# Down projection of a ConvFFN: plain float32 with two stationary column halves, in place of split weights

### Which function is being tuned?

```python
def conv_ffn(h, w_up, conv_w, conv_b, w_down):
    S = h.shape[1]
    u = h @ w_up
    up = jnp.pad(u, ((0, 0), (CONV_WIDTH - 1, 0), (0, 0)))
    c = conv_b
    for j in range(CONV_WIDTH):
        c = c + conv_w[j] * up[:, j:j + S]
    gate, val = jnp.split(c, 2, axis=-1)
    return (jax.nn.gelu(gate, approximate=False) * val) @ w_down

...
    x = x + rms_norm(merged @ w_out[l], post_mix_norm[l])
    h = rms_norm(x, pre_ffn_norm[l])
    x = x + rms_norm(conv_ffn(h, w_up[l], conv_w[l], conv_b[l], w_down[l]), post_ffn_norm[l])
```

### What was edited?

Down units are no longer split: no w_hi, no w_lo, and no a_hi/a_split copies of the activations. The down product uses a_raw and the raw weights as plain float32. The stationary operand of channel half f is 64 columns wide and writes PSUM rows 64f to 64f+63, and the two halves follow each other in the program. a_raw gets four buffers, with the wait on the down unit four pairs earlier moved to VectorE.

```diff
 def whole_weights(n):
-    return UNITS[n][0] == "U" and UNITS[n][1] % 2 == 1
+    return UNITS[n][0] == "D" or UNITS[n][0] == "U" and UNITS[n][1] % 2 == 1
...
-DOWN_AFTER = {n + 2: u for n, u in UP_AFTER.items()}
...
-        a_raw = [place(f"a_raw{i}", [P, 2, OWN], F32, hg_at + 2 * KB + 512 * i) for i in range(2)]
-        a_hl = [place(f"a_hl{i}", [P, 2, 2 * OWN], F32R, hg_at + 3 * KB + KB * i) for i in range(DOWN_LAG)]
+        a_raw = [place(f"a_raw{i}", [P, 2, OWN], F32, hg_at + 2 * KB + 512 * i) for i in range(DOWN_LAG)]
...
-                if n in DOWN_AFTER:
-                    u = DOWN_AFTER[n]
-                    act.wait_ge(a_ready, 2 * u + 2)
-                    if u >= DOWN_LAG:
-                        act.wait_ge(unit_done, done(AT["D", u - DOWN_LAG]))
-                    tell(act.activation(a_hl[u % DOWN_LAG][:, :, 0:OWN], a_raw[u % 2][:, :, :], ACT.Copy), a_hi)
...
                     dve.wait_ge(gelu_done, u + 1)
+                    if u >= DOWN_LAG:
+                        dve.wait_ge(unit_done, done(AT["D", u - DOWN_LAG]))
                     for j in range(2):
...
-                if n in DOWN_AFTER:
-                    u = DOWN_AFTER[n]
-                    dve.wait_ge(a_hi, u + 1)
-                    tell(dve.tensor_tensor(a_hl[u % DOWN_LAG][:, :, OWN:], a_raw[u % 2][:, :, :], a_hl[u % DOWN_LAG][:, :, 0:OWN].bitcast(F32),
-                                           ALU.subtract), a_split)
...
                 split_weights(n)
-                pe.wait_ge(a_split, i + 1)
+                pe.wait_ge(a_ready, 2 * i + 2)
+                w = raw[SLOT[n]][:, :].rearrange("p (f c) -> p f c", f=2)
                 for half in range(2):
                     for f in range(2):
-                        a = a_hl[i % DOWN_LAG][:, f, :]
-                        opens, closes = i == 0 and f == 0, i == PAIRS - 1 and f == 1
-                        hi, lo = weights(n, 2, f, slice(512 * half, 512 * half + 512))
-                        if opens:
-                            pe.matmul(ps[:, 6 + half, :], a, hi, start=True, stop=False, skip_group_check=True)
-                        ins = pe.matmul(ps[0:OWN, 6 + half, :], a[:, 0:OWN], lo, start=False, stop=False, skip_group_check=True)
-                        if not opens:
-                            ins = pe.matmul(ps[:, 6 + half, :], a, hi, start=False, stop=closes, skip_group_check=True)
+                        ins = pe.matmul(ps[OWN * f:OWN * (f + 1), 6 + half, :], a_raw[i % DOWN_LAG][:, f, :],
+                                        w[:, f, 512 * half:512 * half + 512], start=i == 0, stop=i == PAIRS - 1)
```

More of the change, by code:

```diff
@@ L407, in build @@
             sem("wo_sq"), sem("h2_ready"), sem("x2_ready"), sem("x2_sq"), sem("h2t_done"), sem("h2_hi"), sem("h2_split"), sem("rs2_ready"))
-        ut_done, conv_done, gelu_done, a_ready, a_hi, a_split = (
-            sem("ut_done"), sem("conv_done"), sem("gelu_done"), sem("a_ready"), sem("a_hi"), sem("a_split"))
+        ut_done, conv_done, gelu_done, a_ready = sem("ut_done"), sem("conv_done"), sem("gelu_done"), sem("a_ready")
         half_done, both_ready = sem("half_done"), [sem("both_ready_act"), sem("both_ready_dve")]
@@ L952, in _ @@
                     dve.wait_ge(gelu_done, u + 1)
+                    if u >= DOWN_LAG:
+                        dve.wait_ge(unit_done, done(AT["D", u - DOWN_LAG]))
                     for j in range(2):
                         b = 4 * u + 2 + j
-                        tell(dve.scalar_tensor_tensor(a_raw[u % 2][:, j, :], cv[u % 2][:, 2 + j, :], conv[:, 3, b:b + 1],
+                        tell(dve.scalar_tensor_tensor(a_raw[u % DOWN_LAG][:, j, :], cv[u % 2][:, 2 + j, :], conv[:, 3, b:b + 1],
                                                       ge[u % 2][:, j, :], ALU.add, ALU.mult), a_ready)
```

### Where does the old version spend its time?

The page is one execution under the profiler, slowest core; times in us unless marked ns, Lnnn a source line. Parts: engine busy times, 40 slices in busy tenths (PEclk is TensorE's granted clock), DMA queues, the critical chain, the costliest instruction groups (busy, mean ns, idle before and its releaser), DMA issues.

```text
span 426.2 us, 5292 instructions; the slowest of 8 cores (414.3 to 426.2 us)
## 1 busy us (share of the span) xinstructions
PE 382.0 (90%) x2066; PEld 279.6 (66%) x2066; DVE 280.6 (66%) x347; ACT 191.4 (45%) x196; POOL 9.4 (2%) x14
## 2 busy tenths in 40 slices
PE   0879999999999599999998889999669999999973
PEld 0558899788699578699978557665334444554541
DVE  3673998462621056743576876978865799989983
ACT  3760243720410141323453876445535467775831
POOL 0030100000000000000000000000000000000000
PEclk9988899999998979999999969999898999999987
DMA  8960122932427852343376566769999999999600
GB/s 155 335 251 2 40 72 89 291 98 75 136 95 240 169 160 98 118 178 101 115 258 221 175 226 230 249 195 283 327 344 343 349 338 352 344 329 315 242 0 25
DMA packets 15692, 84.83 MB, mean 199 GB/s; under 512 B 1660, under 2 KB 4860, under 8 KB 6196
## 3 DMA queue, kind: packets, MB, share of 16 engines
q1 hardware_dynamic: 11936, 81.46, 57.6%
q10 hardware_dynamic: 3732, 3.04, 3.3%
HBM read 84.22 MB, written 0.28 MB: 198 GB/s over the span
## 4 chain that ended last, share of the span: by engine, by line
PE 73%; DVE 11%; DMA 6%; ACT 5%; ACTq 4%; issue 1%; SPq 1%; DVEq 0%
PE ps L993 18%; PE ps L994 17%; PE ps L995 17%; PE ps L1113 8%; DVE w_lo L693 4%; ACTq L573 4%; DMA x_raw<-in_xT 3%; DMA raw<-in_stream 3%; ACT w_hi L516 2%; PE ps L1264 2%; PE ps L1137 1%; PE ps L1139 1%; PE ps L1188 1%; PE ps L1147 1%; DVE x_sum L714 1%
## 5 line engine op out<-in xcount | busy, mean ns | idle before, releaser
L693 DVE TENSOR_TENSOR w_lo<-raw,w_hi 128x2048 fp32r<-128x2048 f32 (+1 forms) x64 | 145.6, 2276 | 45.5 <-ACT w_hi L516 43.6
L516 ACT ACTIVATE w_hi<-raw 128x2048 fp32r<-128x2048 f32 x63 | 120.7, 1916 | 79.5 <-PE ps L995 40.3
L993 PE MATMUL ps<-xw_hi,w_hi 128*128 128x512 f32 (+1 forms) x128 | 51.0, 398 | 19.5 <-DVE w_lo L705 11.9
L993 PE MATMUL ps<-w_hi,act_hi 128*66 128x512 f32 x132 | 56.7, 429 | 1.7 <-DVE act_lo L910 1.7
L993 PE MATMUL ps<-w_hi,xw_hi 128*128 128x256 f32 (+2 forms) x160 | 53.7, 336 | 0.9 <-ACT sl L609 0.9
L995 PE MATMUL ps<-w_hi,act_lo 128*66 128x512 f32 x132 | 54.0, 409 | 0.0
L994 PE MATMUL ps<-w_lo,act_hi 128*66 128x512 f32 x132 | 53.9, 409 | 0.0
L995 PE MATMUL ps<-w_hi,xw_lo 128*128 128x256 f32 (+2 forms) x160 | 53.2, 332 | 0.0
L994 PE MATMUL ps<-w_lo,xw_hi 128*128 128x256 f32 (+2 forms) x160 | 53.1, 332 | 0.0
L994 PE MATMUL ps<-xw_lo,w_hi 128*128 128x512 f32 (+1 forms) x128 | 49.6, 387 | 0.0
L995 PE MATMUL ps<-xw_hi,w_lo 128*128 128x512 f32 (+1 forms) x128 | 49.2, 384 | 0.0
(11 more groups left out here) (187 smaller groups left out, 394.7 us busy)
## 6 DMA issues: line engine op xcount, KB each, us to landing
raw<-in_stream SPq DMA_DIRECT2D x74, 1024.0 KB, 12.2
x_raw<-in_xT SPq DMA_DIRECT2D x4, 512.0 KB, 11.1
raw<-in_stream SPq DMA_DIRECT2D x2, 512.0 KB, 9.7
table<-lines_scratch ACTq DMA_DIRECT2D x8, 128.0 KB, 12.1
table<-lines_scratch ACTq DMA_DIRECT2D x4, 194.0 KB, 12.2
con<-in_consts SPq DMA_DIRECT2D x1, 338.5 KB, 15.0
w_post<-in_post ACTq DMA_DIRECT2D x1, 264.0 KB
w_pre<-in_pre ACTq DMA_DIRECT2D x1, 264.0 KB
```

The lines of the kernel that those rows point to most:

```text
L516: tell(act.activation(w_hi[HI[n]][:, :], raw[SLOT[n]][:, :], ACT.Copy), hi_done)
L693: tell(dve.tensor_tensor(w_lo[SLOT[n]][:, cols], raw[SLOT[n]][:, cols], w_hi[HI[n]][:, cols].bitcast(F32), ALU.subtract), lo_done)
L993: pe.matmul(dst, w[0], m[0], start=first and i == 0, stop=False)
```

### How fast was the old version?

| | |
|---|---|
| measured time, median of 3 | 428.56 us (428.47 to 431.52) |
| span of the profiled execution, slowest core | 426.2 us |
| spans of the 8 cores | 414.3 to 426.2 us |
| TensorE busy | 382.0 us (90%) |
| VectorE busy | 280.6 us (66%) |
| ScalarE busy | 191.4 us (45%) |
| w_lo on VectorE (L693), one | 2.276 us, 64 of them |
| w_hi on ScalarE (L516), one | 1.916 us, 63 of them |
| a 1024 KB weight load, issue to landing | 12.2 us |

### What did the forecast say?

TensorE was taken to set the pace of the up and down pairs from 320 us to about 403 us. Gains of 5.1 us at the end and 0.6 us for D0 to D5, together 5.7 us, gave 423.0 us, range 419.5 to 430.

### Did it help?

Run time went down by 1.3%.

The changed kernel took 424.84 us (median of 4 runs, 424.18 to 449.37), the kernel before 429.5 us beside it (median of 4 runs). The ratio is 0.9868, with a 95% interval of 0.9825 to 0.991: faster by 1.3%.

What follows compares the result with a forecast made beforehand.

Steps and rivals of the forecast that it cites:

- Whether two column halves run at once: In each new down unit on TensorE, both column halves work at once, so its matmuls cost 1.72 us, not 3.43 us.
- the 442 us that the prediction named for that case: Column halves do not overlap, each down unit costs 3.43 us, kernel 442 us; slower by over 1% had chance 0.18.
- The end of the program: Without splits the last convolution starts at about 405.3 us and D6 to D10 run back to back: 5.1 us gained.
- The half pace of the last but one down unit: Before the change, TensorE idles 2.49 us before D9, then runs it at half pace; no separate size given.
- The interleaved down units: D0 to D5, between up units on TensorE: 1.72 us each instead of 1.85 us, counted as 6 x 0.1 = 0.6 us gain.

### Why was the prediction right, and the step of it that failed?

**The outcome.** The time went from 429.5 to 424.84 us, ratio 0.9868. The main cause is that VectorE and ScalarE no longer split the last down weights. Before, VectorE did two subtractions of 2.3 us each ahead of the last convolution, which started at 408.75 us though its transposes were issued at 404.90 us, and a third one at 411.37 us, between that convolution and the last product of the activations. The last activations came at 415.1 us and the last down unit waited for them. With only the last four down units freed of splits the kernel took 422.14 us (ratio 0.9861), the whole gain. With only the seven earlier ones freed it took 429.32 us (1.001). With the new matmuls in place and all the splits still done it took 428.71 us (1.0027), and when from that kernel the weights' splits alone were taken away, 425.47 us (0.9898). How the loss divides over the single subtractions was not taken apart.

**Whether two column halves run at once: right.** The prediction took it from the attention scores, where 32 plain float32 matmuls on eight tiles started within about 0.9 us. In the changed kernel the eight records of a down unit span 1.94 us; with both halves put in the same 64 columns they span 3.65 us, and the kernel takes 443.02 us, close to the 442 us that the prediction named for that case. The Trainium skill, TensorEngine Tiling (Array Packing), section Key Properties, says that different tiles can load weights and multiply in parallel. The traces agree, with 1.94 us against 3.65 us.

**The end of the program: right in its mechanism.** The prediction expected the end to become 5.1 us shorter, because the last convolution starts earlier and the down units then run without a wait. Measured from the start of the last odd up unit to the fold, the slowest cores of the two profiled executions went from 17.48 us to 12.81 us, 4.67 us less. The five down units and the transposes were put at 9.0 us from the end of that up unit; they took 9.4 us (413.66 - 400.85 less the up unit's 3.43 us), because the new down matmuls have a cost where they begin and end, which the sum lacked. Over all eight cores the end became 4.7 to 6.3 us shorter, 5.6 us on average: every core has 12.81 us after the change, but four had 19.06 to 19.07 us before.

**The half pace of the last but one down unit: it cost next to nothing; that of the last one did cost.** The prediction listed the first among what goes away and did not name the second. On four cores of the kernel with the new matmuls and all the old splits the last but one down unit ran at the full clock, on four mostly at the lower one, and the end was 17.29 to 17.41 us on all of them, for the last unit waited for its activations anyway (1.8 us on the first four, 0.2 to 0.6 us on the others). In the kernel before, the last down unit itself took 3.45 us at the lower clock (granted clock 0.50) on core 0, and 1.86 us on the slowest core, with the same start. That is the 1.6 us by which four of the eight cores had the longer end.

**The interleaved down units: the step that failed.** The prediction counted 0.1 us of gain for each of six (1.72 us in place of 1.85 us), 0.6 us in all; its own figures make 0.13 us each, 0.8 us. In fact a round of up and down units went from 8.29 to 8.47 us, and six of them from 49.77 to 50.80 us, so they cost 1.0 us. The four matmuls do take 1.72 us: four down units in a row span 7.09 us, of which 0.2 us is the overhang of the last record. What was missed lies at the borders. The parts of a round sum to 8.17 us (2.77 us for the even up unit, 0.25 us for the transposes, 3.43 us, 1.72 us), so 0.30 us go in passing from the up unit to the down unit and back. With the matmuls in one column half the round is 10.20 us against a sum of 9.88 us, the same 0.3 us, so they are no price of running side by side. With the new matmuls and all the old splits the round is 8.47 us as well, so they are no price of the missing splits. Before, the parts sum to 8.30 us and the round is 8.29 us: nothing is lost. The kernel that has the new form only in the last four units keeps the old round of 8.29 us and gains as much as the full change (0.9861). The weight loads show the time going. Before, the first load of the down unit came at 386.04 us, while the up unit was still multiplying; in the changed kernel it comes with the first matmul, 0.09 us behind the up unit's 3.43 us, and the first load of the unit behind comes 0.15 us behind the down unit's 1.72 us. The Trainium skill, TensorEngine Tiling (Array Packing), section Key Properties, also says that changing the tiling mode drains TensorE. Such late loads would fit that, but the old down unit alternates between stationary operands of 64 and 128 columns 0.23 us apart without a loss. Which property of the new matmuls costs the 0.3 us was not isolated.

**The sum.** The forecast was 5.1 + 0.6 = 5.7 us of gain, 423 us. On the slowest cores of the two profiled executions 4.67 us gained and 1.2 us given back make 3.5 us, the difference of their spans (426.2 and 422.7 us). The ratio of the timed runs stands for 3.9 to 7.5 us, 5.7 us at its middle. A core whose last down unit ran at the lower clock before gained 1.6 us more, about 5.1 us in all. Which cores set the time in the other runs is not in these two traces, so the difference is accounted for in part only. That the middle of the ratio equals the forecast sum is luck: one of the two terms had the wrong sign.

### What carries over to other kernels?

Ask what a helper engine still has in its queue when the last dependent step arrives: 11 splits of 2.3 us came off VectorE, and only those of the last four down units were worth anything: the kernel took 422.14 us with these four left unsplit and 429.32 us with only the seven others unsplit. Before a plain float32 matmul is put in the place of split ones, look whether it can be paired with a second one in the other column half, as the operands of 64 columns could here: that decided between 1.3% faster and 3.5% slower. A new form that pays at one place of the program may cost at another, so try it on the units at the end alone. Where the slowest core's profile leaves part of the gain open, look at the other cores too.

### What did the runs show of the hardware that was not expected?

- A block of plain float32 matmuls with 64 stationary columns cost 0.3 us beyond its own time where it stood between 66-column matmuls, in one column half (10.20 us for parts of 9.88 us) as in two (8.47 us for 8.17 us). Four such blocks in a row did not pay it each time (32 records in 7.09 us).
- The length of a wait of TensorE did not alone decide the granted clock after it. With the activations' splits taken away and the weights' kept, the last down unit waited 2.84 to 2.88 us on all eight cores; it then took 1.94 us at the upper level of 2.4 GHz on three of them (granted clock 1.00 on core 2) and 2.81 to 3.63 us on five, part or all of it at the lower level of 1.2 GHz (granted clock 0.54 on the slowest core). With the new matmuls and all the old splits, the last but one down unit waited 2.23 to 2.25 us on all eight and took 1.94 us on four, 3.17 to 3.53 us on the other four.
